# Shorter tile chains, a shorter recurrence schedule, and weight preparation ahead of the chains in a fused two-block kernel

### What does this kernel compute?

```python
def _rglru_mixer(u, w_in, conv_w, conv_b, w_r, b_r, w_i, b_i, lam, w_out):
    proj = u @ w_in
    xb, gate = proj[..., :LRU_WIDTH], proj[..., LRU_WIDTH:]
    xc = lax.conv_general_dilated(xb, conv_w[:, None, :], ...) + conv_b      # 4 taps, causal
    xblk = xc.reshape(bn, s, LRU_BLOCKS, LRU_BLOCK_W)
    r = sigmoid(einsum('bsnc,ncd->bsnd', xblk, w_r) + b_r)
    i = sigmoid(einsum('bsnc,ncd->bsnd', xblk, w_i) + b_i)
    log_a = -LRU_C * r * softplus(-lam)
    a = exp(log_a)
    bterm = sqrt(-expm1(2.0 * log_a)) * (i * xc)
    h = associative_scan(combine, (a, bterm), axis=1)
    ...                                                  # silu(gate) * h, then @ w_out
# then: residual, a gated projection (pleg), and a second block of
# x @ w_in, convolution, two-way scan over heads, two output products, an MLP (mlp1, mlp2)
```

### What was edited?

1. `begin()` emits `prepare()` ahead of `advance()`, in the whole kernel: the high and low parts of coming blocks, and the modulation sums that are emitted with them, now stand ahead of the chain steps of finished tiles in the queues of ScalarE and VectorE.
2. The chain of an `xb` tile has three steps after its evacuation in place of four, that of a `gate` tile two in place of four. ScalarE's first operation of either (bias and scale of the first tap; the sigmoid) moves into `evac()`, right behind VectorE's evacuation, with the waits it needs there.
3. The gate tiles `GT` lie in four tiles that `XB` used (two for the value, two for the sigmoid) in place of six tiles of their own, so VectorE's evacuation of a gate waits for the end of the convolutions and for the gate tile before last.
4. The recurrence has 16 parts in place of 27; the pauses between its operations are fewer. Its operations and their number are the same.

```diff
@@ -45,14 +45,14 @@
 NORMED = {"ux": 0, "um": 1, "uc": 2, "u2": 3}
 SQUARES = {"aout": 0, "pleg": 1, "wout": 2, "mlp2": 3}
 
-PARTS_OF = {"recurrence": 27, "prepare_ctx": 26, "conv_branch": 46, "conv_split": 8,
+PARTS_OF = {"recurrence": 16, "prepare_ctx": 26, "conv_branch": 46, "conv_split": 8,
             "ctx_decayed": 8, "ctx_states": 18, "hgrn": 27, "readout": 8}
 
 
 HALVES = ("pleg", "cv", "cg", "q", "hout", "gh", "wout", "mlp1", "mlp2")
 WHOLE = (("pleg", 15), ("wout", 15))
 
-AFTER = {"xb": 4, "gate": 4, "pleg": 3, "cv": 1, "cg": 3, "ff": 1, "fb": 1, "q": 3, "gc": 1, "hout": 1, "gh": 4, "wout": 2, "mlp1": 2}
+AFTER = {"xb": 3, "gate": 2, "pleg": 3, "cv": 1, "cg": 3, "ff": 1, "fb": 1, "q": 3, "gc": 1, "hout": 1, "gh": 4, "wout": 2, "mlp1": 2}
 
 
 
@@ -308,8 +308,8 @@
             advance()
 
     def begin(ahead=LA):
+        prepare(ahead=ahead)
         advance()
-        prepare(ahead=ahead)
         if rows and st["used"] >= st["hold"]:
             row_step()
         skip()
@@ -696,7 +696,7 @@
     UX, UC, UM, DS, PS = split_area(0, 16), split_area(32, 16), split_area(0, 16), split_area(0, 16), split_area(28, 2)
     XCf, XCs, XB = area(32, 8), split_area(32, 8), area(58, 4)
     RR, II, AA, T2 = area(40, 4), area(44, 4), area(48, 4), area(52, 4)
-    H, GT, YS = area(16, 16), area(68, 6), split_area(32, 16)
+    H, GT, YS = area(16, 16), area(58, 4), split_area(32, 16)
     YO, PP = area(32, 16), area(64, 16)
     Vx, Fx, Bx, Qx, Gx = area(0, 8), area(8, 8), area(16, 8), area(24, 8), area(32, 8)
     Vc, Fc, Bc = area(40, 8), area(48, 8), area(56, 8)
@@ -1181,12 +1181,24 @@
             ps, leave = psum(what), left(what)[0]
             if kind not in ("xb", "gate"):
                 w.wait_ge(*full(what))
-            if kind == "gates":
+            if kind == "xb":
+                w.wait_ge(s_par, 32)
+                w.wait_ge(*left(what))
+                w.wait_ge(xc_lo, j - 7)
+                w.wait_ge(h_done, 4 * (j // 4 - 1))
+                act(XCf[:, j % 8, :], XB[:, j % 4, :], ACT.Identity, scale=par("conv_w", 48 + j), bias=par("conv_b", j)).then_inc(
+                    cv_a, 1)
+            elif kind == "gates":
                 g, b, ri, n = j
                 ft = 4 * g + 2 * b + n
                 w.wait_ge(h_done, 4 * g)
                 act((RR if ri == 0 else II)[:, ft % 4, :], ps, ACT.Sigmoid,
                     bias=par("b_r" if ri == 0 else "b_i", ft)).then_inc(leave, 1)
+            elif kind == "gate":
+                w.wait_ge(*left(what))
+                w.wait_ge(xc_v, 16)
+                w.wait_ge(ys_lo, j - 1)
+                act(GT[:, 2 + j % 2, :], GT[:, j % 2, :], ACT.Sigmoid).then_inc(ga, 1)
             elif kind in ("aout", "wout"):
                 w.wait_ge(h_done, 16)
                 if kind == "wout":
@@ -1266,26 +1278,15 @@
                         i.then_inc(y2_s, 1)
 
         def after(kind, j, n):
-            if kind == "xb" and n == 1:
-                w.wait_ge(s_par, 32)
-                w.wait_ge(*left((kind, j)))
-                w.wait_ge(xc_lo, j - 7)
-                w.wait_ge(h_done, 4 * (j // 4 - 1))
-                act(XCf[:, j % 8, :], XB[:, j % 4, :], ACT.Identity, scale=par("conv_w", 48 + j), bias=par("conv_b", j)).then_inc(
-                    cv_a, 1)
-            elif kind == "xb" and n == 3:
+            if kind == "xb" and n == 2:
                 w.wait_ge(xc_v, j + 1)
                 if j >= 8:
                     w.wait_ge(*full(("gates", (j // 4 - 2, 1, 1, 1))))
                 act(XCs[:, j % 8, 0, :], XCf[:, j % 8, :], ACT.Copy).then_inc(xc_hi, 1)
             elif kind == "gate" and n == 1:
-                w.wait_ge(*left((kind, j)))
-                w.wait_ge(gz, j - 2)
-                act(GT[:, 3 + j % 3, :], GT[:, j % 3, :], ACT.Sigmoid).then_inc(ga, 1)
-            elif kind == "gate" and n == 3:
                 w.wait_ge(gz, j + 1)
                 w.wait_ge(*full(("gates", (2 if j < 4 else 3, 1, 1, 1))))
-                act(YS[:, j, 0, :], GT[:, j % 3, :], ACT.Copy).then_inc(ys_hi, 1)
+                act(YS[:, j, 0, :], GT[:, j % 2, :], ACT.Copy).then_inc(ys_hi, 1)
             elif kind == "pleg" and n == 2 and (kind, j) not in WHOLE:
                 w.wait_ge(*left((kind, j)))
                 s = area(58 + j % 4, 1)[:, 0, :]
@@ -1325,9 +1326,8 @@
             act(RW, bank[row_bank(n)][:, :], ACT.Copy).then_inc(row_a, 1)
 
         def recurrence(g):
+            yield
             for k in range(4):
-                yield
-                yield
                 ft = 4 * g + k
                 w.wait_ge(sp_ok, 1)
                 w.wait_ge(*left(("gates", (g, k // 2, 0, k % 2))))
@@ -1336,11 +1336,13 @@
                 act(RR[:, k, :], RR[:, k, :], ACT.Tanh, scale=psp[:, ft:ft + 1])
                 w.wait_ge(a_own, e)
                 act(T2[:, k, :], AA[:, k, :], ACT.Square).then_inc(dec, 1)
-            for _ in range(6):
-                yield
+                if k:
+                    yield
+                yield
+            yield
             w.wait_ge(rc_v, g + 1)
             act(T2, RR, ACT.Sqrt).then_inc(rc_s, 1)
-            for _ in range(13):
+            for _ in range(7):
                 yield
 
         def prepare_ctx(_):
@@ -1675,9 +1677,10 @@
                 tt(XB[:, j % 4, :], ps, RX, ALU.mult).then_inc(leave, 1)
             elif kind == "gate":
                 w.wait_ge(*full(what))
-                w.wait_ge(x_sq, 2)
-                w.wait_ge(ys_lo, j - 2)
-                tt(GT[:, j % 3, :], ps, RX, ALU.mult).then_inc(leave, 1)
+                w.wait_ge(cv_a, 16)
+                w.wait_ge(xc_v, 16)
+                w.wait_ge(ys_lo, j - 1)
+                tt(GT[:, j % 2, :], ps, RX, ALU.mult).then_inc(leave, 1)
             elif kind == "g":
                 s = Gx[:, j, :]
                 w.wait_ge(sg_a, j + 1)
@@ -1695,7 +1698,7 @@
                 tt(y, y, cross(what), ALU.add).then_inc(leave, 1)
 
         def after(kind, j, n):
-            if kind == "xb" and n == 2:
+            if kind == "xb" and n == 1:
                 x, xc = XB[:, j % 4, :], XCf[:, j % 8, :]
                 w.wait_ge(cv_a, j + 1)
                 w.wait_ge(*left((kind, j)))
@@ -1708,19 +1711,19 @@
                         mark(i)
                     else:
                         i.then_inc(xc_v, 1)
-            elif kind == "xb" and n == 4:
+            elif kind == "xb" and n == 3:
                 w.wait_ge(xc_hi, j + 1)
                 tt(XCs[:, j % 8, 1, :], XCf[:, j % 8, :], raw(XCs[:, j % 8, 0, :]), ALU.subtract).then_inc(xc_lo, 1)
-            elif kind == "gate" and n == 2:
+            elif kind == "gate" and n == 1:
+                w.wait_ge(ga, j + 1)
                 w.wait_ge(h_done, j + 1)
                 w.wait_ge(*left((kind, j)))
-                w.wait_ge(ga, j + 1)
-                mark(tt(GT[:, j % 3, :], GT[:, j % 3, :], H[:, j, :], ALU.mult))
+                mark(tt(GT[:, j % 2, :], GT[:, j % 2, :], H[:, j, :], ALU.mult))
                 marked()
-                tt(GT[:, j % 3, :], GT[:, j % 3, :], GT[:, 3 + j % 3, :], ALU.mult).then_inc(gz, 1)
-            elif kind == "gate" and n == 4:
+                tt(GT[:, j % 2, :], GT[:, j % 2, :], GT[:, 2 + j % 2, :], ALU.mult).then_inc(gz, 1)
+            elif kind == "gate":
                 w.wait_ge(ys_hi, j + 1)
-                tt(YS[:, j, 1, :], GT[:, j % 3, :], raw(YS[:, j, 0, :]), ALU.subtract).then_inc(ys_lo, 1)
+                tt(YS[:, j, 1, :], GT[:, j % 2, :], raw(YS[:, j, 0, :]), ALU.subtract).then_inc(ys_lo, 1)
             elif kind in ("pleg", "cv", "cg", "q") and n == 1 and (kind, j) not in WHOLE:
                 s = {"pleg": area(58 + j % 4, 1)[:, 0, :], "cv": CV[:, (j - 40) % 8, :], "cg": SQ[j % 2],
                      "q": Qx[:, j % 8, :]}[kind]
@@ -1829,15 +1832,16 @@
                 tt(II[:, k, :], II[:, k, :], XCf[:, 4 * (g % 2) + k, :], ALU.mult)
                 return stt(RR[:, k, :], T2[:, k, :], 1.0, RR[:, k, :], ALU.add, ALU.mult)
 
-            for _ in range(5):
-                yield
+            yield
             for k in range(4):
-                yield
-                yield
-                i = inputs(k)
-            i.then_inc(rc_v, 1)
-            for _ in range(6):
-                yield
+                if k:
+                    yield
+                    inputs(k - 1)
+                yield
+            inputs(3).then_inc(rc_v, 1)
+            yield
+            yield
+            yield
             w.wait_ge(rc_v, g + 1)
             for k in range(4):
                 ft = 4 * g + k
```

More of the change, by code:

```diff
@@ L1830, in inputs @@
                 return stt(RR[:, k, :], T2[:, k, :], 1.0, RR[:, k, :], ALU.add, ALU.mult)
-            for _ in range(5):
-                yield
-            for k in range(4):
-                yield
-                yield
-                i = inputs(k)
-            i.then_inc(rc_v, 1)
-            for _ in range(6):
-                yield
+            yield
```

(9 more changed lines are left out.)

### Where does the old version spend its time?

How to read it: one execution, slowest core, us unless ns; L and a number is a source line. 1 busy time by engine, 2 the same in 40 slices (tenths; PEclk the granted TensorE clock), 3 DMA queues, 4 the chain that set the end, 5 groups by cost and what they waited for, 6 DMA issues and landing times.

```text
span 2107.0 us, 31928 instructions
## 1 busy us (share of the span) xinstructions
PE 2065.9 (98%) x12888; PEld 1834.6 (87%) x12888; DVE 1563.5 (74%) x2326; ACT 1034.2 (49%) x1563; POOL 82.5 (4%) x73
## 2 busy tenths in 40 slices
PE   8999999999999999999999999999999999999997
PEld 8999998878888888999999888778888888888886
DVE  6888987779798776577879899586766766656665
ACT  6876445656422323545544455455445434434543
POOL 0000020110000000000000001200000000000012
PEclk9999999999999999999999999999999999999999
DMA  7778887667434666444447989545875765555552
GB/s 278 239 237 288 297 313 261 228 197 252 161 100 150 203 234 239 133 140 141 140 131 291 334 294 337 172 160 182 278 246 186 257 213 197 181 192 197 188 178 95
DMA packets 122547, 449.92 MB, mean 214 GB/s; under 512 B 13728, under 2 KB 13856, under 8 KB 121888
## 3 DMA queue, kind: packets, MB, share of 16 engines
q1 hardware_dynamic: 122400, 447.88, 62.5%
HBM read 443.63 MB, written 4.19 MB: 213 GB/s over the span
## 4 chain that ended last, share of the span: by engine, by line
PE 72%; DVE 2%; ACT 1%; issue 0%; POOL 0%; POOLq 0%; ACTq 0%
PE bank L841 72%; DVE WL L1522 0%; DVE AR L1529 0%; DVE SR L1529 0%; PE bank L973 0%; DVE AR L1622 0%; PE bank L1004 0%; ACT AR L1118 0%; DVE AR L1522 0%; POOL AR L2125 0%; ACT AR L1117 0%; ACT SR L1118 0%; ACT WH L1117 0%; ACT L1118 0%; POOL AR L2127 0%
## 5 line engine op out<-in xcount | busy, mean ns | idle before, releaser
L841 PE MATMUL bank<-SR,WH 128*128 128x512 f32 (+1 forms) x6880 | 1811.6, 352 | 18.0 <-DVE WL L1522 7.7
L841 PE MATMUL bank<-SR,WL 128*128 128x256 f32 (+1 forms) x5088 | 1209.9, 289 | 1.6 <-DVE SR L1529 1.6
L841 PEld LDWEIGHTS bank<-SR,WH 128*128 128x128 f32 x6880 | 1096.8, 191 | 76.4 <-issue 20.4
L841 PEld LDWEIGHTS bank<-SR,WL 128*128 128x128 f32 x5088 | 964.9, 190 | 157.4 <-DVE SR L1529 3.3
L1117 ACT ACTIVATE WH<-WF 128x1024 fp32r<-128x1024 f32 x636 | 671.3, 1057 | 460.1 <-PE bank L841 418.4
L1522 DVE TENSOR_TENSOR WL<-WF,WH 128x1024 fp32r<-128x1024 f32 x636 | 771.6, 1225 | 131.3 <-ACT WH L1117 127.6
L1117 ACT ACTIVATE AR<-bank 128x256 f32<-128x256 f32 (+1 forms) x264 | 105.2, 409 | 332.1 <-PE bank L841 321.8
L1529 DVE SCALAR_TENSOR_TENSOR AR<-WF,SM,AR 128x512 f32<-128x512 f32 (+1 forms) x210 | 208.2, 1017 | 4.5
L1522 DVE TENSOR_TENSOR AR<-AR 128x256 f32<-128x256 f32 (+9 forms) x374 | 154.6, 442 | 57.8 <-ACT AR L1118 34.7
L1522 DVE TENSOR_TENSOR AR<-bank,AR 128x256 f32<-128x256 f32 (+1 forms) x200 | 86.3, 433 | 103.0 <-ACT AR L1117 71.4
L2120 POOL TENSOR_TENSOR AR<-AR 128x256 f32<-128x256 f32 x56 | 67.0, 1197 | 2007.2 <-ACT AR L1118 2007.0
(11 more groups left out here) (83 smaller groups left out, 453.6 us busy)
## 6 DMA issues: line engine op xcount, KB each, us to landing
WF<-in_mlp SPq DMA_DIRECT2D x256, 512.0 KB, 4.2
WF<-in_mod SPq DMA_DIRECT2D x192, 512.0 KB, 5.1
WF<-in_w_in SPq DMA_DIRECT2D x176, 512.0 KB, 4.3
WF<-in_a_in SPq DMA_DIRECT2D x64, 512.0 KB, 5.2
WF<-in_a_out SPq DMA_DIRECT2D x32, 512.0 KB, 6.1
WF<-in_ple_g SPq DMA_DIRECT2D x32, 512.0 KB, 4.5
WF<-in_w_out SPq DMA_DIRECT2D x32, 512.0 KB, 5.8
WF<-in_pw SPq DMA_DIRECT2D x16, 512.0 KB, 3.3
```

The lines of the kernel that those rows point to most:

```text
L841: return tensor.matmul(o, l, r, start=start, stop=stop, skip_group_check=True)
```

### How fast was the old version?

| | before |
|---|---|
| median of 3 runs | 2103.5 us (2102.04 to 2108.77) |
| the profiled execution's own time | 2108.77 us |
| its span | 2107.0 us |
| granted TensorE clock, mean | 0.991 |
| PE (matmuls) busy | 2065.9 us, 98% |
| PEld (weight loads) busy | 1834.6 us, 87% |
| DVE (VectorE) busy | 1563.5 us, 74% |
| ACT (ScalarE) busy | 1034.2 us, 49% |

### What did the forecast say?

TensorE was taken to bound the stage where the chains change. A gain of 1 to 2 us from the order against some 2 us for four denser recurrences summed to about zero: 2103.5 us, range 2098 to 2112 us.

### Did it help?

The edit cost 1.2% of the run time.

| | before | changed |
|---|---|---|
| median | 2102.5 us (2102.04 to 2108.77, 5 runs) | 2128.6 us (2126.45 to 2131.29, 5 runs) |
| ratio of the times | | 1.0121, 95% interval 1.0106 to 1.0137 |
| span of the profiled execution | 2107.0 us | 2128.6 us |
| granted TensorE clock, mean | 0.991 | 0.991 |
| PE busy | 2065.9 us, 98% | 2070.1 us, 97% |

The account below looks back on a forecast made before the run.

Parts of the forecast that it names:

- the stage could give back about 3 us at most: Stage where the chains change, 50 to 200 us: some 24 matmuls at 0.12 us below best rate, about 3 us.
- the blocks prepared ahead would take up most of ScalarE's stands: In the recurrences: blocks prepared ahead should absorb most ScalarE stands, leaving 0 to 1 us for each of four.
- a gate's sigmoid would hold ScalarE until the tile is out of PSUM: At gate tiles: the sigmoid holds ScalarE until evacuation; counted within the 2 us charged in all.
- the denser recurrence costs 0 to 1 us each, 2 us in all: Four recurrences: square root with table load comes about five parts earlier, ScalarE may stand for VectorE; 2 us in all.
- strongest way to the other side: Bunched recurrence uses up the low parts' lead; TensorE stands 2 to 4 us in each of four; about 2114 us.
- the new order gains 1 to 2 us: Whole kernel: low parts ahead of chain steps cut TensorE's 7.7 us of waits for them; gain 1 to 2 us.
- the operations stay the same: Stage where the chains change: VectorE and ScalarE do the same operations as before.

### Why was the prediction wrong?

Forecast was no change, 2103.5 us, with 2112 us as the upper end; the kernel took 2128.6 us, 26 us more than before.

**The main cause.** ScalarE's first operation on a finished tile was moved up, right behind VectorE's evacuation of the tile. ScalarE's queue runs in order, so it now stands until VectorE has got there (with the recurrence in 27 parts, until the recurrence's last scan, which the `xb` tile's operation needs too), and behind it stand the high parts of the coming weights, which need nothing from that tile. With these shorter chains alone the kernel took 12.2 us more; taken out of the change, they gave back 19 of 26 us (2128.6 to 2109.6), 12.6 of them by the `xb` chain and 6.5 by the `gate` chain with its narrower room. The moved operation and the step fewer in each chain were not measured apart: that the stand is what costs is read from the traces. In the changed kernel ScalarE waited 32.0 us for VectorE between 50 and 200 us, up to 6.4 us at a time; a stand of 6.3 to 6.5 us was there in all four kernels with the short `xb` chain, and in the four with the long one it never stood for VectorE for as long as 5 us.

**That the stage could give back about 3 us at most: nothing against it, but not tested.** TensorE was busy for 149.0 of 150 us there, and 24 matmuls short of the best rate. This is a bound on a gain; it says nothing of a loss. TensorE at 99% busy was fed by two engines at 88% and 77% (132.0 and 114.8 of 150 us), and their lead over it was what the change could spend.

**That the blocks prepared ahead would take up most of ScalarE's stands: this step failed.** The prediction saw that a gate's sigmoid would hold ScalarE until the tile is out of PSUM, and put that and the denser recurrence together at 2 us in all; the same move for the `xb` tile, in the stage where the recurrences run, it did not count. The shorter chains alone cost 12.2 us. The lead was three blocks at most, each some 2.9 us of TensorE (24 matmuls at 0.12 us). A stand of 6.4 us is as long as two of them, and stands of 1.7 to 2.1 us follow at the next tiles. The lead did not come back: in the changed kernel ScalarE did not wait once between 50 and 200 us for a free buffer for a high part (14.6 us before, 26.3 us with the new order alone).

**That the denser recurrence costs 0 to 1 us each, 2 us in all: mis-sized.** Alone it cost 9.6 us, 2.4 us for each of four, and the change with the old recurrence put back took 6.8 us less (2128.6 to 2121.9). The prediction's strongest way to the other side, that the bunched recurrence uses up the lead of the low parts, 2 to 4 us in each recurrence and about 2114 us, had this part right: with the denser recurrence alone the kernel took 2113.0 us, and TensorE waited 5.7 us for low parts from 50 to 200 us in place of 0.5. It left out that the chains would cost as much again and more. The step that was missed is that the recurrence goes back and forth between the two engines, and a pause between its operations left the other engine time to get ahead. With the pauses cut, VectorE stood 19.7 us for ScalarE (3.3 us before), up to 3.7 us at its first input.

**That the new order gains 1 to 2 us: wrong, in sign.** Alone it was 2.5 us slower (ratio 1.0013, 1.0003 to 1.0022). The profiled executions show a gain and a loss: with the new order the 4957 matmuls behind the first stage took some 3 us less (805.6 to 807.7 us in five kernels, 808.6 to 810.4 us in three with the old order), and the 5607 behind those some 2.5 us more (956.0 to 960.1 beside 954.8 to 955.7 us), with two stands of TensorE, of 0.9 and 1.8 us, that the old order does not have. The prediction counted only the gain. Why those stands come, and why the medians end 2.5 us apart, stays open. It is no fixed cost: beside the short chains the order cost 6.6 us more (2115.6 to 2121.9, each beside its own before), beside the denser recurrence it gave back 3.4 us (2113.0 to 2109.6), which is within the intervals of these two.

**That the operations stay the same: right, and of no help.** VectorE's and ScalarE's busy times changed by under 1% (1563.5 to 1559.6 and 1034.2 to 1026.7 us). The loss lies in who stands behind whom. And a stand of TensorE can cost more than its length: 0.8 us after the end of a wait of 2.74 us its matmul pairs came to take 0.63 us in place of 0.40, for 3.2 us, a further 1.4 us, at a granted clock of 0.50 (1.2 GHz). From 50 to 200 us the mean granted clock fell from 1.00 to 0.95. The Trainium skill (TensorE: Matmul & The Clock Gate, section "HAM oscillation — how this bites in real kernels") describes TensorE starting at the lower clock after each wait for its data, in a loop that waits on transfers. This trace agrees in part, with VectorE as what TensorE waited for: three of its seven stands of over 1.3 us were followed by the lower clock, and a stand of 2.54 us was not.

### What carries over to other kernels?

Moving an operation earlier in an in-order queue moves its wait earlier too. Before counting what it saves, find which instructions now stand behind that wait, and whether they needed it; here they were the weights for TensorE, the engine that sets the time. Where work alternates between two engines, the pauses that a timetable leaves between its steps can be lead and not slack, as here: take them out, or tie the engines closer, only with the longest wait of each in view, since busy shares (77% and 88% here) don't show it.

### What did the runs show that was not expected?

With the new order alone ScalarE waited more for a free buffer (26.3 us in place of 14.6), so the weights were further ahead, and the kernel still took 2.5 us more. And the parts don't add up: order and denser recurrence together cost 6.2 us, where they cost 2.5 and 9.6 us one by one. Order and chains together cost 18.8 us (2.5 and 12.2 one by one), a difference that the spread of the runs could make.
